# Adding the causal mask of the forgetting heads on VectorE, inside the row maximum, instead of on TensorE

**Trace summary.** How to read it: one execution, slowest core, us unless ns; L and a number is a source line. 1 busy time by engine, 2 the same in 40 slices (tenths; PEclk the granted TensorE clock), 3 DMA queues, 4 the chain that set the end, 5 groups by cost and what they waited for, 6 DMA issues and landing times. The chain is left out here.

```text
span 352.7 us, 6512 instructions; the slowest of 8 cores (346.2 to 352.7 us)
## 1 busy us (share of the span) xinstructions
PE 337.6 (96%) x2808; PEld 302.6 (86%) x2808; DVE 157.7 (45%) x276; ACT 118.1 (33%) x215; POOL 28.3 (8%) x50
## 2 busy tenths in 40 slices
PE   8799999996999999999999999999999999999991
PEld 8799999995789797999796979979969888999761
DVE  0695714629460333424413328319418372764142
ACT  1697863241312430311200444323204241521130
POOL 8001514000000000000000000210000000300000
PEclk9899999999899999999999999999999999999998
DMA  6999943392030006315003659550007928970001
GB/s 146 291 287 307 289 143 124 122 319 93 2 119 2 0 5 237 119 29 211 2 1 121 238 241 297 212 149 2 0 2 254 371 93 270 300 288 3 2 7 59
DMA packets 17246, 50.73 MB, mean 144 GB/s; under 512 B 3689, under 2 KB 10985, under 8 KB 13114
## 3 DMA queue, kind: packets, MB, share of 16 engines
q1 hardware_dynamic: 17218, 50.32, 43.1%
HBM read 48.54 MB, written 1.77 MB: 143 GB/s over the span
## 5 line engine op out<-in xcount | busy, mean ns | idle before, releaser
L669 PE MATMUL bank<-w_hiR,hT_hi 128*128 128x256 f32 (+1 forms) x256 | 75.2, 294 | 2.9 <-DVE w_loR L1451 2.0
L669 PE MATMUL bank<-w_hiR,hT_lo 128*128 128x256 f32 (+1 forms) x256 | 72.7, 284 | 0.0
L669 PE MATMUL bank<-w_loR,hT_hi 128*128 128x256 f32 (+1 forms) x256 | 72.6, 284 | 0.0
L669 PEld LDWEIGHTS bank<-w_hiR,hT_hi 128*128 128x128 f32 x256 | 49.0, 191 | 5.7 <-issue 4.5
L669 PEld LDWEIGHTS bank<-w_loR,hT_hi 128*128 128x128 f32 x256 | 49.0, 191 | 0.0
L669 PEld LDWEIGHTS bank<-w_hiR,hT_lo 128*128 128x128 f32 x256 | 48.9, 191 | 0.0
L678 PE MATMUL bank<-hT_hi,w_hiR 128*128 128x346 f32 (+1 forms) x144 | 48.1, 334 | 0.0
L678 PE MATMUL bank<-hT_hi,w_loR 128*128 128x346 f32 (+1 forms) x144 | 46.4, 322 | 0.0
L678 PE MATMUL bank<-hT_lo,w_hiR 128*128 128x346 f32 (+1 forms) x144 | 46.2, 321 | 0.0
L1224 DVE TENSOR_TENSOR kT<-bank,scale_all 128x346 f32<-128x346 f32 (+1 forms) x24 | 12.1, 512 | 46.9 <-PE bank L678 42.9
L966 ACT ACTIVATE v_nat<-bank,x_rs 128x256 f32<-128x256 f32 x32 | 15.2, 475 | 49.1 <-PE bank L669 49.1
(11 more groups left out here) (216 smaller groups left out, 538.2 us busy)
## 6 DMA issues: line engine op xcount, KB each, us to landing
w_C<-in_w_cat SPq DMA_DIRECT2D x8, 1024.0 KB, 9.1
k_buf<-in_cache_k SPq DMA_DIRECT2D x8, 1024.0 KB, 6.9
v_buf<-in_cache_v SPq DMA_DIRECT2D x8, 1024.0 KB, 10.2
w_rawR<-in_w_cat SPq DMA_DIRECT2D x6, 1024.0 KB, 7.3
x_raw<-in_x_all SPq DMA_DIRECT2D x4, 1024.0 KB, 11.7
x_nat<-in_x_nat SPq DMA_DIRECT2D x8, 512.0 KB, 8.6
w_rawR<-in_w_cat SPq DMA_DIRECT2D x2, 528.0 KB, 11.2
w_rawC<-in_w_cat SPq DMA_DIRECT2D x1, 1024.0 KB, 6.5
```

The source lines that it names most:

```text
L669: mm = pe.matmul(bank[:, b, 0:wide], h[:, k, t * P:t * P + P], w[:, k, 0:wide], start=(k == 0 and m == 0), stop=(k == KD - 1 and m == 2))
```

**Old kernel.**

| what | before |
|---|---|
| median of 3 runs (range) | 352.69 us (352.37 to 354.31) |
| the profiled execution's own time | 354.45 us |
| its span on the slowest core (core 2) | 352.7 us |
| spans of the 8 cores | 346.2 to 352.7 us |
| mean granted TensorE clock of the cores | 0.987 to 0.996 |
| TensorE busy | 337.6 us (96%) |
| VectorE busy | 157.7 us (45%) |
| ScalarE busy | 118.1 us (33%) |

**Reference program.**

```python
s = jnp.einsum("bqhd,bkhd->bhqk", q, k) * (HEAD_DIM ** -0.5)
bias = cq[..., None] - ck[..., None, :]           # cumulative log-forget
mask = k_pos[None, :] <= q_pos[:, None]
p = jax.nn.softmax(jnp.where(mask, s + bias, -jnp.inf), axis=-1)
return jnp.einsum("bhqk,bkhd->bqhd", p, v)
```

**Patch.** For forgetting heads the mask matmul is left out, and the matmul of the forget sums opens the accumulation. VectorE's `tensor_reduce` (row maximum) becomes a `tensor_tensor_reduce`, which adds the bf16 mask to the scores, writes the sum back in place in PSUM and gives the row maximum as its accumulated output. Stick-breaking heads keep their mask matmul. ScalarE reads the scores from PSUM afterwards as before.

```diff
+LOWEST = -(2.0 ** 120)
...
                 for hh in range(2):
                     for half in range(2):
                         out = bank[:, SC + 2 * hh + half, :]
-                        pe.matmul(out, identb[:], mask[:, 512 * half + sb_:512 * half + sb_ + 512], start=True, stop=False,
-                                  skip_group_check=True)
-                        if not sb_:
-                            pe.matmul(out, pick_p[:, 2 * p + hh, :], c_hl[:, 512 * half:512 * half + 512], start=False,
+                        if sb_:
+                            pe.matmul(out, identb[:], mask[:, 512 * half + 1:512 * half + 513], start=True, stop=False,
+                                      skip_group_check=True)
+                        else:
+                            pe.matmul(out, pick_p[:, 2 * p + hh, :], c_hl[:, 512 * half:512 * half + 512], start=True,
                                       stop=False, skip_group_check=True)
...
                 if not is_sb(p):
                     dve.wait_ge(sc_ready, p + 1)
-                    dve.tensor_reduce(rowmax[:, h:h + 1], flat(bank[:, SC + 2 * hh:SC + 2 * hh + 2, :]), AX.X, ALU.max
-                                      ).then_inc(max_done, 1)
+                    s = flat(bank[:, SC + 2 * hh:SC + 2 * hh + 2, :])
+                    dve.tensor_tensor_reduce(out=s, in0=s, in1=mask[:, 0:SEQ], scale=1.0, scalar=LOWEST, op0=ALU.add, op1=ALU.max,
+                                             accum_out=rowmax[:, h:h + 1]).then_inc(max_done, 1)
```

**Forecast.** TensorE was taken to bound the kernel: 2.9 us gained at pairs 1 to 3 and 0.97 to 1.6 us at pair 0, together 3.9 to 4.5 us, VectorE's addition hidden, give 348.8 us; 8 chances in 10 for 347.9 to 350.8 us.

**Outcome.** Faster: a run takes 1.1% less time than it did.

| | before | after |
|---|---|---|
| median device time | 352.53 us (4 runs, 352.37 to 354.31) | 349.11 us (4 runs, 348.58 to 349.43) |
| ratio of the times | | 0.9893, 95% interval 0.9864 to 0.9921 |
| profiled execution: span of the slowest core | 352.7 us | 347.6 us |
| TensorE busy, matmuls | 337.6 us, 2,808 | 333.7 us, 2,792 |
| VectorE busy | 157.7 us | 158.1 us |

The kernel is 3.42 us (1.0%) faster. The first rows are the page after: busy time and share of each engine, with the number of instructions.

The account below looks back on a forecast made before the run.

Parts of the forecast that it names:

- What bounds: Stretch of the forgetting pairs: TensorE, busy 96% of the span, bounds; what it no longer issues comes off the end.
- The worth of a matmul: Pairs 1 to 3: half of 1.94 us for eight matmuls goes, about 0.97 us a pair, 2.9 us together.
- the predicted 3.9 us or more: All four forgetting pairs: 16 mask matmuls fewer on TensorE gain 3.9 to 4.5 us together.
- The first pair: Pair 0, at a lower rate: gain 0.97 us if the slow stretch lasts as long, up to 1.6 us if it shrinks.
- The new operation: VectorE, each forgetting head: 1.3 to 1.5 us, where the row maximum over 1,024 columns takes 1.23 us.
- the idle time of VectorE behind the first pair: VectorE's chain behind pair 0: 0.91 us idle, so two operations 0.3 us longer each lose nothing.
- What a slower operation would have cost: At half rate, 2.4 us, pair 0 gives back some 1.5 us, gain 2.5 us; later pairs' transposes come three fills later.

**Why the prediction held, and where it did not.**

The main cause of the measured gain is shown: 16 matmuls that TensorE no longer issues, at 0.20 us each, 0.81 to 0.83 us for each of the four forgetting pairs, 3.27 us of the 3.42 us by which the kernel became faster. With the mask matmuls taken out and the old row maximum kept, the kernel took 349.27 us, where the whole change took 349.11 us; with the mask matmuls kept and only the new VectorE operation put in, 352.29 us against 352.65 us, no difference that can be told. The gain comes from TensorE, and VectorE's part neither adds nor takes away: in the stretches of each core behind the first pair's start it shows no more than 0.02 us.

**What bounds.** The prediction said that TensorE, busy 96% of the span, bounds this stretch, and that what it does not issue comes off the end. That held to 0.1 us: the stretch from the first forgetting pair to the end became 3.27 us shorter, and the matmuls were worth four times 0.81 us.

**The worth of a matmul: mis-sized.** The prediction halved the 1.94 us of four mask and four forget-sum matmuls and took 0.97 us a pair. But the two kinds do not cost the same. Without the mask, the four forget-sum matmuls take 1.13 us (0.28 us each), so the mask's four were worth 0.81 us. With the eight matmuls grouped by kind the mask's were 0.17 us apart and the forget sums' 0.30 us. The mask's weight load is bf16 and took 0.096 us in the trace before, that of the forget sums is fp32 and took 0.201 us there, a sign that the halves need not be equal. This term, 0.16 us too much for each of four pairs, accounts for the step from the predicted 3.9 us or more to the measured 3.4 us.

**The first pair.** There the prediction had two ways: the same gain as at the other pairs if the slow stretch of the clock ends after the same time, or up to 1.6 us if it shrinks with the work. The first is what happened: 0.8 us less both on cores whose clock fell (26.96 to 26.13 us) and on those whose clock stayed (25.36 to 24.53 us). The granted clock shows it too: on the slowest core it was 0.50 from 87.2 to 90.6 us before and from 85.5 to 88.9 us after, equally long with less work in it.

**The new operation.** Predicted were 1.3 to 1.5 us for a head, measured 1.23 us and 0.14 us for reading the accumulator. The two overlap, so that from start to start a head takes 1.39 us where the reduce took 1.33 us. That the idle time of VectorE behind the first pair would absorb it held: that idle time fell from 0.91 to 0.78 us, and the one wait of TensorE for VectorE in this stretch, for the move of new values out of their bank (v_new), stayed at 0.87 us. With the new operation alone, the mask matmuls kept, it was 0.86 us.

**What a slower operation would have cost: wrong.** The prediction argued that at the later three pairs the transposes come three fills later, so only the first pair could give time back, and that at half the rate, 2.4 us, 2.5 us of the gain would be left. With the operation done twice at the later three pairs alone (some 2.7 us a head) the kernel took 354.65 us, slower than before. The transposes were not what waited. The fills behind the scores were: VectorE moves a q fill out of its bank only after both row maxima, and TensorE wants that bank again 0.54 us later at the third pair. An operation of 2.4 us, two a pair, would end some 2 us later than the one measured (an estimate from 2.4 and 1.39 us), again far over 0.54 us. At the first pair the 1.89 us that doubling cost came by the same wait, for a q fill, and not by a longer wait for v_new. So the prediction held because the operation kept the reduce's rate, not because there was room for a slow one.

**What to carry to other kernels.**

When matmuls of two kinds alternate, do not halve their common pitch: look at the weight loads of each kind, or group them by kind in one run. Before work moves to an engine that looks idle, find the slack of everything that stands behind it in that engine's queue, buffer releases first, and not only that of the consumer of its own result. When the span of the slowest core moves by more than the times, split it at a common instruction and compare stretches on cores at the same clock.

**What the runs showed of the hardware that was not expected.**

The operation that adds a bf16 mask from SBUF to fp32 scores in PSUM, writes them back in place and takes the row maximum passes 128 x 1,024 values in 1.23 us, as long as the maximum alone. The read of its accumulator shows as 0.14 us, of which 0.06 us lengthen the distance from start to start.

TensorE's clock fell behind some waits of 1.69 to 2.81 us in the middle of the kernel. A fall ahead of pair 0 cost 1.6 us (26.96 against 25.36 us), one at pair 2 1.5 us. With the operation done twice for all pairs it cost only 0.74 us (27.16 against 26.42 us) behind the wait for a q fill at pair 0, and there the 0.55 us wait for v_new that other cores had was gone. The windows of the slowest core of the changed kernel, from behind its wait of 2.42 us ahead of pair 0 (columns: stretch, its length, busy time of each engine, granted clock, DMA share, GB/s):

```profile
84.00:86.00 2.00, 1.03 (x4) 0.81 (x4) 1.77 (x4) 0.00 (x0) 0.00 (x0) 0.87 0.00 0
86.00:88.00 2.00, 2.00 (x6) 0.85 (x6) 0.00 (x0) 0.00 (x0) 0.00 (x0) 0.50 0.00 0
88.00:90.00 2.00, 2.00 (x9) 0.75 (x6) 0.29 (x1) 0.00 (x0) 0.00 (x0) 0.78 0.00 0
90.00:92.00 2.00, 2.00 (x18) 2.00 (x18) 1.97 (x4) 0.73 (x1) 0.00 (x0) 1.00 0.04 8
```

0.50 is the lower level, 1.2 GHz, while TensorE is busy all the time; then it is back at 2.4 GHz. Another core of the same kernel, which waited 1.69 us, stayed at 2.4 GHz:

```profile
82.10:83.80 1.70, 0.03 (x1) 0.01 (x1) 1.63 (x3) 0.00 (x0) 0.00 (x0) 1.00 0.00 0
83.80:86.90 3.10, 3.08 (x13) 1.42 (x13) 0.85 (x3) 0.00 (x0) 0.00 (x0) 1.00 0.00 0
```

The length of the wait alone does not decide: with VectorE's half of the change alone a core waited 2.08 us and kept its clock, and with the operation done twice at the later pairs another core's clock fell behind 1.69 us. In that last kernel every core waited 1.9 us for its q fill at the third pair, and the clock fell on three of the eight.
